# A hybrid decoder layer: the causal query and key projections as seven block products

**Profile.** One profiled execution on the slowest core, in us unless ns is written; L12 is line 12 of the kernel. 1 busy time (PEld: TensorE's weight loads), 2 busy tenths in 40 slices (PEclk: granted clock), 3 DMA queues, 4 the chain that ended last, 5 costly groups with the idle time before them and its releaser, 6 DMA issues.

```text
span 601.5 us, 12333 instructions
## 1 busy us (share of the span) xinstructions
PE 589.6 (98%) x4915; PEld 548.2 (91%) x4915; DVE 371.0 (62%) x775; ACT 298.5 (50%) x613; POOL 97.6 (16%) x182
## 2 busy tenths in 40 slices
PE   8999999999999999999999999999998999999996
PEld 7999999888999999999988887799998999998675
DVE  3952213696613885565736655646999989977432
ACT  6954443576545522344554545556543544553243
POOL 2000100000002214647644422100000000020000
PEclk9999999999999999999999999999999999999998
DMA  8536443220235756788566534122221341376012
GB/s 284 178 89 227 144 148 132 71 71 2 71 89 170 255 185 215 205 238 229 149 201 212 165 108 147 58 72 71 71 78 44 127 141 36 106 235 223 0 38 105
DMA packets 58443, 81.04 MB, mean 135 GB/s; under 512 B 4601, under 2 KB 48177, under 8 KB 58130
## 3 DMA queue, kind: packets, MB, share of 16 engines
q1 hardware_dynamic: 49394, 54.28, 27.9%
q0 software_dynamic: 8848, 25.71, 14.0%
q10 hardware_dynamic: 144, 0.26, 0.1%
HBM read 72.99 MB, written 7.24 MB: 133 GB/s over the span
## 4 chain that ended last, share of the span: by engine, by line
PE 85%; DVE 7%; ACT 3%; issue 2%; DMA 2%; SPq 0%; ACTq 0%; DVEq 0%
PE pj L869 17%; PE pj L870 17%; PE pj L871 17%; PE pt_bank L982 3%; PE ps L880 2%; PE po_bank L1026 2%; DVE w_lo L1822 2%; PE ps L966 2%; PE po_bank L1009 1%; PE ps L1205 1%; DVE mix_t L2234 1%; PE ps L1206 1%; PE ps L1207 1%; PE ps L1306 1%; PE ps L1305 1%
## 5 line engine op out<-in xcount | busy, mean ns | idle before, releaser
L869 PE MATMUL pj<-xh,w_hi 128*128 128x260 f32 x832 | 239.9, 288 | 0.0
L870 PE MATMUL pj<-xh,w_lo 128*128 128x260 f32 x832 | 235.0, 282 | 0.0
L871 PE MATMUL pj<-xl,w_hi 128*128 128x260 f32 x832 | 234.9, 282 | 0.0
L869 PEld LDWEIGHTS pj<-xh,w_hi 128*128 128x128 f32 x832 | 156.7, 188 | 5.1 <-issue 4.2
L870 PEld LDWEIGHTS pj<-xh,w_lo 128*128 128x128 f32 x832 | 156.7, 188 | 0.2
L871 PEld LDWEIGHTS pj<-xl,w_hi 128*128 128x128 f32 x832 | 156.7, 188 | 0.0
L1793 DVE TENSOR_TENSOR w_lo<-w_raw,w_hi 128x1024 fp32r<-128x1024 f32 x54 | 64.1, 1220 | 87.3 <-ACT w_hi L1371 87.2
L1371 ACT ACTIVATE w_hi<-w_raw 128x1024 fp32r<-128x1024 f32 x54 | 54.5, 1050 | 2.9 <-DMA w_raw<-in_w_out 2.9
L1462 ACT ACTIVATE region<-pj 128x260 f32<-128x260 f32 x28 | 10.8, 385 | 47.7 <-PE pj L871 47.7
L1519 ACT ACTIVATE work<-pt_bank 128x512 f32<-128x512 f32 (+3 forms) x40 | 21.3, 532 | 19.7 <-PE pt_bank L982 19.0
L869 PE MATMUL ps<-oh,w_hi 128*128 128x260 f32 x96 | 27.5, 286 | 2.5 <-DVE mix_t L2234 2.0
(11 more groups left out here) (436 smaller groups left out, 1322.3 us busy)
## 6 DMA issues: line engine op xcount, KB each, us to landing
w_raw<-in_w_in SPq DMA_DIRECT2D x64, 512.0 KB, 4.3
ring<-in_cache_diff_kv POOLq DMA_DIRECT2D x24, 256.0 KB, 3.5
w_raw<-in_w_out SPq DMA_DIRECT2D x8, 512.0 KB, 4.9
ring<-in_cache_mem_kv POOLq DMA_DIRECT2D x12, 256.0 KB, 4.0
out<-stage SPq DMA_DIRECT2D x11, 256.0 KB
w_raw<-in_w_mem_kv SPq DMA_DIRECT2D x4, 512.0 KB, 7.9
region<-in_x_prompt SPq DMA_DIRECT2D x4, 512.0 KB, 10.4
out<-narrow SPq DMA_DIRECT2D x8, 256.0 KB
```

The lines of the kernel that those rows point to most:

```text
L869: pe.matmul(out, wh, mh, start=(i == 0), stop=False)
L870: pe.matmul(out, wl, mh, start=False, stop=False)
L871: last = pe.matmul(out, wh, ml, start=False, stop=(i == n - 1))
```

**Old kernel.**

- time, median of 3: 604.8 us (603.64 to 605.28)
- profiled execution: 603.16 us, span 601.5 us
- TensorE busy: 589.6 us (98%), 4915 products
- VectorE busy: 371.0 us (62%)
- ScalarE busy: 298.5 us (50%)
- chain that ended last: PE 85%, DVE 7%, ACT 3%, issue 2%, DMA 2%
- VectorE busy in 60 to 80 us: 3.67 of 20 us
- ScalarE busy in 60 to 80 us: 7.42 of 20 us
- longest wait of TensorE for VectorE: 1.6 us, at the start of the second merged projection (453.5 us)

**Reference program.**

```
def branch_inputs(x, g_norm, w_in):
    h = rms_norm(x, g_norm) @ w_in                  # (520 tokens x 1024) @ (1024 x IN_WIDTH), fp32
    qa, ka, va, za, qkv_b, zb, qm, zm, gates = jnp.split(h, IN_SPLIT_POINTS, axis=-1)
    ...
def diff_attend(q, k, v, q_pos, k_pos, lam, lam_init, g_subln, slopes):
    s = jnp.einsum('bqhcd,bkhcd->bhcqk', q, k).astype(jnp.float32) * (A_DQK ** -0.5)
    ...
```

**Patch.** Chunks 2, 3, 0 and 1 are done by seven block products as well, with their own four token sums (`late` = 0) and one buffer of weight sums. All weights ahead are addressed as a ring of quarter-chunk entries. On ScalarE the entries of chunk 2 are rounded after the last unit of chunk 4; on VectorE the token sums are made before the first of those entries. In the later stage the fourth token sum is split inside the second merged projection instead of ahead of it. At the beginning, six warm-up products stand between the two that spread the gain.

```diff
-HALVED = (22, 26, 30, 23, 27, 31)
+HALVED = (2, 3, 0, 1, 22, 26, 30, 23, 27, 31)
+N_EARLY = 4
 PIECES = ("w11", "w12", "s2", "s3", "s1", "s4", "w22")
...
+            def project_early(n):                                  # TensorE
+                v, e, out = EARLY.index(n), E0[n], PRODUCTS[0]
+                if v == 0:
+                    pe.wait_ge(s_ev, U0[n])
+                pe.wait_ge(s_cp, v)
+                block_product(out[0], e, xh, xl, 0, first_half)
+                pe.wait_ge(s_u, NQ * v)
+                block_product(out[1], e + 1, xh, xl, 4, first_half)
+                run_beside(n, 0)
+                block_product(out[2], e + 2, *sums(0, 2, v == 0), 0, every)
+                block_product(out[3], e + 3, *sums(0, 3, v == 0), 0, every)
+                run_beside(n, 1)
+                block_product(out[4], e + 4, *sums(0, 1, v == 0), 0, every)
+                run_beside(n, 2)
+                block_product(out[5], e + 5, xh, xl, 4, second_half)
+                pe.wait_ge(s_u, NQ * v + 1)
+                block_product(out[6], e + 6, *sums(0, 4, v == 0), 0, every)
+                run_beside(n, 3)
...
-            spread_gain()
+            spread_gain(0)
+            warm_up(6)
+            spread_gain(1)
             warm_up(6)
...
-            for n in range(3, N_A):
-                project_chunk(n)
+            project_chunk(3)
+            for n in EARLY:
+                project_early(n)
...
-            for n in range(2, N_A):                                # ScalarE
+            for n in (2, 3):
                 for k in range(2 if n == 2 else 0, 4):
                     evacuate_unit(n, k)
                     run_beside(n, k)
-                hi_split(n + 2)
...
+                    if (n, k) == (2, 3):
+                        hi_sum(0, 3)
+                        hi_sum(0, 2)
+                    if (n, k) == (3, 0):
+                        hi_sum(0, 1)
+                    if (n, k) == (3, 1):
+                        hi_sum(0, 4)
+                    if k == 3 or (n == 3 and k == 1):
+                        for e in range(E0[n] + 8 + 2 * (k // 2) * (n - 2), E0[n] + 8 + (4 if k == 3 else 2)):
+                            hi_entry(e)
+            for n in EARLY:
+                v = EARLY.index(n)
+                act.wait_ge(s_q, NQ * v + 1)
+                if v:
+                    act.wait_ge(s_u, NQ * (v - 1) + 2)
+                act.activation(p_1, PRODUCTS[0][0], ACT.Copy).then_inc(s_cp, 1)
+                for i in range(NQ):
+                    if RING[E0[n] + 8 + i][0] in EARLY:
+                        hi_entry(E0[n] + 8 + i)
...
-            for n in range(2, N_A):                                # VectorE
-                run_beside(n)
-                lo_split(n + 2)
...
+            def add_early(n):
...
+                lo_next(0)
...
+                dve.wait_ge(s_cp, v + 1)
+                add(c11, p_1, 1)
+                lo_next(1)
...
+                add(c21, u_3, 6)
+                lo_next(6)
+
+            x_sum(0, 3)
+            x_sum(0, 2)
+            x_sum(0, 1)
+            lo_sum(0, 3)
+            lo_sum(0, 2)
+            x_sum(0, 4)
+            for i in range(4):
+                lo_entry(E0[2] + 8 + i)
+            lo_sum(0, 1)
+            lo_sum(0, 4)
+            for i in range(4):
+                lo_entry(E0[3] + 8 + i)
+            for n in EARLY:
+                add_early(n)
...
-                    if n == PLAIN_LAST:
-                        lo_sum(4)
...
                 mixed_lo(4 * m + 2)
+                if m == 1:
+                    lo_sum(1, 4)
                 lo_entry(e + 2)
                 lo_entry(e + 3)
```

More of the change, by code:

```diff
@@ L80, in build_kernel, with in_ring @@
     NQ = len(PIECES)
[L82 to L86, removed]
+    EARLY, LATE = STRAS[:N_EARLY], STRAS[N_EARLY:]
+    PLAIN_LAST = LATE[0] - 1
     while SEQ[PLAIN_LAST][0] != "in":
         PLAIN_LAST -= 1
+    def in_ring(n):
+        return n in STRAS or N_THIRD + 2 <= n < N_OUT
+    RING, E0, MADE = [], {}, [0]
+    for n in range(len(SEQ)):
+        E0[n] = len(RING)
+        if n < N_OUT:
+            RING += [(n, p) for p in (PIECES if n in STRAS else ((0, 0), (0, 1), (1, 0), (1, 1)))]
+        MADE.append(MADE[-1] + (E0[n + 1] if n + 1 in E0 else len(RING)) - E0[n] if in_ring(n) else MADE[-1] + 2)
     def ring_at(e):
-        return (1 + e // 4) % 2, 4 * (e % 2), 128 * (e % 4 // 2)
+        return e // 4 % 2, 4 * (e % 2), 128 * (e % 4 // 2)
     def w_at(n, kt, tile):
-        if n < N_THIRD:
-            return n % 2, kt, 128 * tile
         slot, k0, c0 = ring_at(E0[n] + 2 * tile + kt // 4)
         return slot, k0 + kt % 4, c0
-    H0 = 2 * (N_THIRD + 2)
     def made(e):
-        return H0 + e - 7
+        n = RING[e][0]
+        return MADE[n] + e - E0[n] + 1
     def out_made(m):
-        return H0 + len(RING) - 7 + m - 2 * N_OUT
+        return MADE[m // 2] + m % 2 + 1
     x_p = ins["x_prompt"].rearrange("a t d -> (a t) d")
@@ L157, in build_kernel @@
         early.close()
+        t_12a = sb("first_x_sums_12", [128, 2, 2, 4, HALF], f32r, early)
+        early.close()
         oz = sb("oz", [128, KT, TT])
@@ L176, in build_kernel @@
         gate = sb("gate", [128, 3, 2, TT])
+        sb("below_first_x_sums_34", [128, D - 64], f32, early)
+        t_34a = sb("first_x_sums_34", [128, 2, 2, 4, HALF], f32r, early)
+        early.close()
         g_fin = sb("g_fin", [128, D])
@@ L195, in build_kernel @@
         low.close()
+        x_raw_a = sb("first_x_raw", [128, 4, 4, HALF], f32, low)
+        low.close()
         v_b = sb("v_b", [128, 3, QT, 256], f32, early)
@@ L198, in build_kernel @@
         vT = sb("vT", [128, 4, TT], f32, early)
+        ssum_a = sb("first_weight_sums", [128, 4, 4, 128], f32, low)
+        low.close()
         ring = sb("ring", [128, 2, 2, 512], f32, early)
@@ L233, in build_kernel, with x_count @@
         first_half, second_half = slice(0, HALF), slice(HALF, TT)
[L234 to L237, removed]
+        XSUM = ({i: ((t_12a, t_34a)[i // 3][:, (i - 1) % 2, 0, :, :], (t_12a, t_34a)[i // 3][:, (i - 1) % 2, 1, :, :])
+                 for i in range(1, 5)},
+                {1: (t_13[:, 0, 0, :, :], t_13[:, 0, 1, :, :]), 2: (t_2[:, 0, :, :], t_2[:, 1, :, :]),
+                 3: (t_13[:, 1, 0, :, :], t_13[:, 1, 1, :, :]),
+                 4: (xh[:, 0:4, second_half], xl[:, 0:4, second_half])})
+        XRAW = ({i: x_raw_a[:, i - 1, :, :] for i in range(1, 5)},
+                {3: x_raw[:, 0, :, :], 2: x_raw[:, 1, :, :], 1: x_raw[:, 2, :, :], 4: x_raw4[:, :, :]})
         X_ORDER = (3, 2, 1, 4)
+        def x_count(late, i):
+            return 4 * late + X_ORDER.index(i) + 1
+        BUILD_AT = {(25, 0): 3, (25, 2): 2, (29, 0): 1, (29, 2): 4}
         SUM_AT = {(25, 2): 3, (29, 0): 2, (29, 2): 1}
@@ L317, in build_kernel @@
                 pt_bank[:, :], po_bank[:, :]]
-        PRODUCTS = [w[:, 0:HALF] for w in (*bank[0:5], pj[0], pj[1])]
+        PRODUCTS = ([w[:, 0:HALF] for w in (pj[0], pj[1], *bank[2:6], pj[1])],
+                    [w[:, 0:HALF] for w in (*bank[0:5], pj[0], pj[1])])
+        BESIDE_AFTER = {1: 0, 3: 1, 4: 2, 6: 3}
         s_raw = [sem(f"raw_loaded{i}") for i in range(3)]
@@ L444, in wait_entry_used @@
                 eng.wait_ge(s_pp, 4 * j + 2 * p[0] + 2)
+            elif n <= 2:
+                eng.wait_ge(s_pj, U0[n + 1])
             else:
@@ L459, in wait_raw_used, with units_of, wait_evacuated @@
                 wait_made(eng, E0[n] + (NQ - 1 if n in STRAS else 2 + half))
-        def units_of(kind):
-            return {"mem": 2, "in": 4}.get(kind, 0)
+        def units_of(n):
+            return 0 if n in EARLY else {"mem": 2, "in": 4}.get(SEQ[n][0], 0)
+        def wait_evacuated(eng, n):
+            if n in EARLY:
+                eng.wait_ge(s_u, NQ * (EARLY.index(n) + 1))
+            else:
+                eng.wait_ge(s_ev, U0[n + 1])
         def pj_of(u):
@@ L470, in build_kernel @@
         U0 = [0]
-        for kind, _ in SEQ:
-            U0.append(U0[-1] + units_of(kind))
+        for n in range(len(SEQ)):
+            U0.append(U0[-1] + units_of(n))
         def ev_of(key):
@@ L851, in warm_up, with spread_gain @@
                     pe.matmul(pj[0][:, 0:128], ones[:, :], ones[:, :], start=True, stop=True)
-            def spread_gain():
+            def spread_gain(c):
                 pe.wait_ge(s_gain[0], 16)
-                for c in range(2):
-                    last = pe.matmul(bank[2 + c], ones[0:1, :], g_row[:, 512 * c:512 * c + 512], start=True, stop=True)
-                last.then_inc(s_gb, 1)
+                pe.matmul(bank[2 + c], ones[0:1, :], g_row[:, 512 * c:512 * c + 512], start=True,
+                          stop=True).then_inc(s_gb, 1)
             def product(out, parts, hi_m, lo_m, late=None):
@@ L893, in project_unit @@
                     wait_low(pe, 2 * n)
-                    late = 2 * n + 2
+                    late = out_made(2 * n + 1)
```

(123 more changed lines are left out.)

76 lines of the change are left out of this document (39 added, 37 removed).

**Outcome.** New time over old: 1.0239, so slower.

| | before | after |
|---|---|---|
| time, median of 5 | 603.64 us (602.48 to 605.28) | 616.59 us (614.54 to 621.62) |
| ratio after : before | | 1.0239, 95% interval 1.0216 to 1.0261 |
| profiled execution | 603.16 us, span 601.5 us | 621.62 us, span 619.9 us |
| TensorE: products, busy | 4915, 589.6 us | 4879, 591.8 us |
| VectorE busy | 371.0 us | 416.1 us |

The kernel became 13 us slower.

What follows compares the result with a forecast made beforehand. The prediction took TensorE as the limit in the projections, where the change acts. Its terms: 604.8 + 12 + 1.7 + 0.4 - 5.7 - 0.5 - 0.7 = 612 us, range 607.5 to 615.5.

Steps and rivals of the forecast that it cites:

- TensorE bounds the kernel there, a chunk is 84 products in place of 96: In the projections TensorE has no idle time; a causal chunk of 96 products becomes seven block products, 84.
- The evacuation of chunk 5's first unit is held behind VectorE's list, 12 us: ScalarE awaits VectorE's weight sum, evacuating at about 63 us; TensorE stands still from 51.6 to about 63.4, 12 us.
- The clock falls meanwhile, 1.7 us: During TensorE's wait for the held evacuation the clock should fall, to 0.50 for some 3.4 us, costing 1.7 us.
- The first block product waits 0.4 us for the last evacuation: At the start of the first changed chunk, the block product waits about 0.4 us for the last evacuation.
- The four chunks give 5.7 us, all on the path: In the projections, seven block products remove 1.43 us per causal chunk, 5.7 us for four, all on the path.
- The warm-up products give 0.5 us, the moved token sum 0.7: Six products at the beginning may hold the clock, 0.5 us; the token sum moved behind the mixing gives 0.7 us.

**Why the prediction had the direction right and the size wrong.**

The main cause: the seven products need four sums of token blocks, and VectorE starts making them only 11.5 us ahead of when TensorE could have begun the first changed chunk (at 49.2 us in the trace, where chunk 5, the one ahead of it, would have ended near 60.7 us: TensorE stopped at 55.0 and two units of 2.87 us were left), while the list up to the first weight sum takes 15.6 us. With the additions, roundings and subtractions of these sums left out, and the order of all else kept, the kernel took 601.95 us instead of 616.59, and its ratio to the kernel before fell from 1.0239 to 1.0025. The form that the loss took is the order of ScalarE's program: it asks for the weight sum at the end of VectorE's list before it evacuates chunk 5's first unit, so TensorE stood still for 12.1 us. With the evacuations put first this wait vanished, yet the kernel still took 611.13 us: TensorE then waited 3.0 us for VectorE at the first changed chunk itself, and 2.4 us at the staging of a transposed block in it. With one token sum of 3.8 us moved into an idle stretch of VectorE the wait fell from 12.1 to 8.3 us and the time to 611.76 us.

The Trainium skill (VectorE: DVE Perf Modes, section "The TRN2 errata") gives an fp32 addition of two tensors (N + 151) / 0.96 ns; an estimate from it for 1040 elements is 1241 ns, and the trace agrees with 1.24 us.

Point by point:

- **TensorE bounds the kernel there, a chunk is 84 products in place of 96.** Right of the kernel before, and the products saved are worth something: without any token sums, with the evacuations first and staging buffers of their own, the kernel was faster, at 599.82 us (ratio 0.9957). With the sums kept and the evacuations first, VectorE is the limit at the first of the four chunks: with buffers of their own besides, TensorE was idle for 7.9 of 20 us there and VectorE for 0.4.
- **The evacuation of chunk 5's first unit is held behind VectorE's list, 12 us.** Right: 12.1 us.
- **The clock falls meanwhile, 1.7 us.** It fell: the granted clock was 0.50 from 60 to 70 us. The cost was undersized: the first unit behind the wait took 5.2 us in place of 2.87, 2.3 us more. The Trainium skill (TensorE: Matmul & The Clock Gate, "What's actually happening") names 1.2 GHz as the idle level and 2.4 GHz as the full one, which are the 0.50 and 1.00 of the rows.
- **The first block product waits 0.4 us for the last evacuation.** Right: 0.5 us.
- **The four chunks give 5.7 us, all on the path.** This is the step that failed. It took the block products to run at TensorE's pace once the first had begun. From the first of them to the attention only 1.8 us were won (48.6 against 50.4 us), and the attention's scores, behind them, took 1.4 us longer (49.1 against 47.7). The prediction followed the products, the additions and the weights and gave the stores of the transposed keys and values no term: they stand behind the loads of weights in SyncE's program, a load waits longer for the buffer of weights that seven products read (four loads took 18.27 and 22.04 us to be issued, against 12.85), and ScalarE waited 4.4 and 5.7 us for a staging buffer. TensorE's share is a wait of 1.8 us and, in the profiled execution, a second stretch near half clock behind it (0.62 and 0.53 from 102 to 106 us, some 1.7 us). With the evacuations first and staging buffers of their own for the blocks that had waited, the wait of 1.8 us was gone and the scores took 47.7 us again; in the time of the whole kernel this could not be resolved against the evacuations first alone (609.19 and 611.13 us, intervals that overlap). It could without token sums: 601.95 us with the common buffers, 599.82 with those of their own and the evacuations first, ratios to the kernel before of 0.9996 to 1.0054 and 0.9942 to 0.9972.
- **The warm-up products give 0.5 us, the moved token sum 0.7.** Together they gave nothing that can be seen: the two parts alone took 602.94 us, ratio 1.0017 (0.9994 to 1.0039). The late wait of TensorE moved from the second merged projection to the third. What each does by itself is not shown.

The prediction's sum adds 7.2 us; 13.0 were measured between the medians. The profiled executions differ by 18.5 us, by 15.1 without the 3.4 us at the beginning, and 12.1 + 2.3 + 0.5 - 1.8 + 1.4 = 14.5 us of these are named above. That the medians are closer is not explained by a run; the second stretch near half clock need not come in every execution, as behind a like wait of 1.7 us, with one token sum made earlier, the clock stayed at 1.00 and the four chunks won 3.6 us. The range ended at 615.5 us since the 5.7 us and the two small gains were subtracted whole.

**What to carry to other kernels.**

A scheme that trades products for sums moves work to the engine that makes the operands; count when its list ends against when TensorE first needs it, not only its busy share (VectorE was 3.67 of 20 us busy just behind this place, and still the limit). Where an engine both prepares operands and frees banks, nothing that waits for a third engine should stand ahead of freeing a bank: here one such wait took 12.1 us, though with the evacuations first only some 6 us came back, as the list itself was too long. Where chunks are in use for longer, look also at stores that stand behind loads in the same queue, as their delay comes back through the staging buffers.

**What the runs showed of the hardware that was not expected.**

The clock at the beginning differs between executions of kernels that begin alike. With the same six warm-up products the granted clock stood at 0.50 for the whole of 14 to 20 us in the profiled execution of the kernel after, where chunk 4 then ended 3.4 us later than before (48.12 against 44.72 us), and at 1.00 in that of the kernel before with only the warm-up products and the moved token sum added:

```profile
14.00:20.00 6.00, 6.00 (x46) 5.12 (x46) 5.93 (x12) 5.71 (x15) 0.00 (x0) 1.00 0.90 304
```

It was 1.00 too with the evacuations first, with their own buffers besides, and with one token sum made earlier, three kernels whose beginning is that of the kernel after. Before the change it was 0.72 over the same 6 us. A pause of TensorE near 10 us went ahead in the kernel after (1.2 us), the one before with those two parts added (0.6) and the one before (0.7), and the kernel with own buffers and no token sums had two such waits at the beginning (1.2 and 1.1 us) and a clock of 1.00 over its first 20 us. So the pause alone does not decide it; why one execution falls and another does not stays open, and differences of 3 us between single executions of these kernels say little.
